# One inference step of a hybrid encoder layer: the delta rule's slot in another order on four engines

## The chip, the core and the metric
The kernel runs on one core of a Trainium2 chip. The metric is the device time of one execution in microseconds. The core's engines run side by side and meet at semaphores: TensorE (PE in rows; PEld is its weight load), VectorE (DVE), ScalarE (ACT), GpSimd (POOL) and SyncE (SP), which issues most of the DMA transfers. All data are float32.

## The reference
One layer for 1024 new frames and for 32 frames of a running stream: a normalised input times one projection matrix; its columns go to a gated delta rule with 8 heads of width 128 and to a latent attention; both results go through one output projection and a final norm. The part that matters here is the delta rule, a recurrence over frames:

```
S_t = e^{g_t} S_{t-1} + beta_t k_t (v_t - e^{g_t} S_{t-1}^T k_t)^T
o_t = S_t^T q_t / sqrt(128)
```

The reference evaluates it in blocks: within a block a lower triangular matrix `L` (products of the keys, times the decay) is inverted, and the state `S` is carried from block to block. `o` is then normalised by the root of its mean square and multiplied by a gate.

## The kernel before
The stages stand one behind another: the projection, the delta rule (`delta_rule`, tiles named `gdn_`), the attention, and the output projection. The delta rule works on 9 chunks of 128 frames (the ninth is the running stream), all 8 heads at once, each phase in two halves `g` of four heads.

The inverse of I + L is built in levels. Blocks of 16 x 16 are inverted by substitution on VectorE: `substitute(c, rows)` (L877, L879) does for each row 1 to 15 a product `m` and a sum `x`, each waiting for the one before. Its input `Lrep` is the chunk's diagonal blocks, each copied to 16 partitions. They get there through memory: SyncE's `bounce(c)` (L642, L645) waits for the second half of `L`, writes eight blocks to a scratch tensor, waits for them, and reads the scratch back in one copy of 1 MB whose outermost dimension is the 8 blocks. ScalarE spreads the result into the block diagonal `Y` (`expand`, L721). Two doubling levels on TensorE (X, P4, Y4, X4 and P5, Y5, X5) and a corner (P6, Y6) complete the inverse. `C4` and `C5` are GpSimd's masked copies of `L` for the levels.

A slot `c` is one turn of all engines, and in it they work on several chunks: kS, qS, y, dS and Ay (state and output) of chunk c; X to Y6 of chunk c+1; the transposes qT and kT, the decay D and the keys' products G of chunk c+2; the output's transpose oT of chunk c-1. `each_slot` runs c from -2 to 9. Every engine's order in a slot is written out by hand in its own `slot` function, and a `Ledger` counts what each has done, so that another engine can wait for an item by its name. The eight PSUM banks are four pairs, handed to the phases in the order of `PHASES`: a phase waits until its pair's earlier user, four phases back, has been read (`FREED`).

Names on VectorE: `R` (L889) is kS's part, the right side from which TensorE computes y. `sse` is the sum of squares of q and k; GpSimd takes its power, `rs` (L698); from that come five small instructions on 128 x 8 numbers, `kb`, `nlam`, `nle`, `sqc` and `sq2` (`coefficients`, L849 to L856). `qe` and `o` (L897, L915) are the two parts of the output, `S` (L908) the new state from GpSimd's decayed copy `Sd`, and `L` (L867, tile `gdn_lmat`) the product of G and ScalarE's `dLb`, which is the decay scaled by `nlam` (L784). `var` is the output's mean square, from ScalarE's squares `osq`; GpSimd's power of it, `orms`, gives `orr`, and GpSimd scales the output by it (`on`, L685). GpSimd's `gmh` and `gml` (L678, the growth products) are D's inputs.

Of the kernel before, what the change touches and what calls it, by code (L numbers as in the profile page):

```python
# [5 lines left out]
F32 = mybir.dt.float32  # L6
# [10 lines left out]
EPS = 1e-6  # L17
# [503 lines left out]
def delta_rule(nc, a, d, cols, ident, out, g_all, g_hi, g_lo, beta, eg, egl, edl):  # L521
# [4 lines left out]
    with ExitStack() as ctx:  # L526
# [44 lines left out]
        POOL = Ledger(s, "pool", early=["gmh", "gml", "rs"], solve=["C4", "C5"], state=["Sd", "orms"], tail=["on", "mix_lo"])  # L571
# [20 lines left out]
        PHASES = ["kS", "qT", "kT", "qS", "y", "D", "dS", "G", "Ay", "oT", "X", "P4_", "Y4_", "X4_", "P5_", "vT", "Y5_", "X5_", "A", "P6", "aT", "Y6"]  # L592
# [68 lines left out]
        @block.gpsimd  # L661
        def _(pool):
            pool.memset(mhalf[:], -0.5).then_inc(set_up, 1)
            pool.memset(S[:, 0], 0.0).then_inc(set_up, 1)
            pool.wait_ge(set_up, 2)
            pool.wait_ge(consts_in, 16 * CONSTS)

            def mask(c, k, name, C):

                if k == 0:  # L670
                    DVE.wait(pool, c, "L1")
                PE.wait(pool, c - 1, f"P{4 + k}_1")
                POOL.done(pool.tensor_tensor(C[:], lmat[:, c % 2], level[:, k:k + 1, :].to_broadcast(full), ALU.mult), c, name)

            def growth(c, name, gm, g):

                PE.wait(pool, c - 1, "D1")
                POOL.done(pool.tensor_tensor(gm[:], lower[:, None, :].to_broadcast(full), g[:, c, :, None].to_broadcast(full), ALU.mult), c, name)  # L678

            def slot(c, live):  # L680
                if live(c + 1):
                    mask(c + 1, 0, "C4", C4)
                if live(c - 1):
                    DVE.wait(pool, c - 1, "orr")
                    POOL.done(pool.tensor_tensor(o[:, (c - 1) % 2], o[:, (c - 1) % 2], orr[:, :, None].to_broadcast(full), ALU.mult), c - 1, "on")  # L685
                if live(c + 2):
                    growth(c + 2, "gmh", gm_hi, g_hi[:].bitcast(F32))
                    growth(c + 2, "gml", gm_lo, g_lo[:])
                if c + 3 == LAST:

                    PE.wait(pool, LAST - 3, "qS1")
                    pool.memset(qkv[:, LAST % 3, :, DEC:], 0.0).then_inc(sample_padded, 1)
                if live(c):
                    DVE.wait(pool, c - 1, "S1")
                    POOL.done(pool.tensor_tensor(Sd[:], S[:, stream(c)], egl[:, c, :, None].to_broadcast(full), ALU.mult), c, "Sd")
                if live(c + 2):
                    DVE.wait(pool, c + 2, "sse")
                    POOL.done(pool.tensor_tensor(rs[:], sse[:], mhalf[:], ALU.pow), c + 2, "rs")  # L698
                if live(c + 1):
                    mask(c + 1, 1, "C5", C5)  # L700
                if live(c - 1):
                    ACTS.wait(pool, c - 1, "mix_hi")
                    POOL.done(pool.tensor_tensor(mix_lo[:, (c - 1) % 2], mix[:], mix_hi[:, (c - 1) % 2].bitcast(F32), ALU.subtract), c - 1, "mix_lo")
                if live(c):
                    DVE.wait(pool, c, "var")
                    POOL.done(pool.tensor_tensor(orr[:], var[:], mhalf[:, 0:HEADS], ALU.pow), c, "orms")

            each_slot(slot)

        @block.scalar  # L710
        def _(act):
# [54 lines left out]
            def slot(c, live):  # L766
# [6 lines left out]
                if live(c + 2):  # L773
                    DVE.wait(act, c, "aI1")
                    for g in G2:
                        PE.wait(act, c + 2, f"D{g}")
                        ACTS.done(act.activation(dL[:, (c + 2) % 2, half(g)], bank(at("D", c + 2, g)), ACT.Exp), c + 2, f"dL{g}")
                    DVE.wait(act, c + 2, "nlam")
                    DVE.wait(act, c + 1, "L1")
                    for g in G2:  # L780
                        ACTS.wait(act, c + 2, f"dL{g}")
                        for h in range(HF):
                            k = HF * g + h
                            last = act.activation(dLb[:, k], dL[:, (c + 2) % 2, k], ACT.Copy, scale=nlam[:, k:k + 1])  # L784
                        ACTS.done(last, c + 2, f"dLb{g}")
                if live(c + 1):
                    expand(c + 1)
# [6 lines left out]
                if live(c + 1):  # L794
                    PE.wait(act, c, "Y6")
                    evacuate(c + 1, "X", X)
# [5 lines left out]
                if live(c + 1):  # L802
                    PE.wait(act, c, "X5_1")
                    evacuate(c + 1, "P4_", pc)
# [23 lines left out]
        def _(dve):  # L828
# [51 lines left out]

            def slot(c, live):
                if live(c):
# [41 lines left out]
                if live(c):  # L924
                    ACTS.wait(dve, c, "osq")
                    DVE.done(dve.tensor_tensor(var[:], oss[:], sq2[:, c], ALU.mult), c, "var0")
                    own(c, "var0")
                    DVE.done(dve.tensor_scalar(var[:], var[:], EPS, None, ALU.add), c, "var")
# [18 lines left out]
        def _(pe):  # L947
# [39 lines left out]
            def slot(c, live):  # L987
# [1130 lines left out]
```

## Time and profile before
| | us |
|---|---|
| median of three runs | 2587.37 (2584.19 to 2587.85) |
| profiled execution | 2585.61, of which its span 2583.8 |
| TensorE busy in the span | 2347.6 (91%) |
| VectorE, ScalarE, GpSimd busy | 1051.7, 746.8, 463.0 |
| delta rule, from its first instruction to the next stage's first matmul | 1191 to 1637 |

The page's busy time is a mean over stages with different limits: TensorE is almost always busy in the projection and the output projection, and less so in the delta rule, whose engines hand work to each other several times in a slot. What limits that stage is read from the timeline of its slots: each row has a start, a length, the engine, the line and tiles, and behind it, in brackets, how long the engine had been idle and what ended that.

### The profile page before, as it was taken

The page shows a single profiled execution, that of the slowest core. Times are in us where ns is not written, and L with a number is a line of the kernel's source. Part 1 is how long each engine was busy: PE and PEld are TensorE (multiplying, and loading weights), DVE is VectorE, ACT ScalarE, POOL GpSimd, SP SyncE. Part 2 cuts the span into 40 slices and gives each one's busy share as a digit, 9 for nine tenths or more (in the row PEclk, how much of TensorE's full clock was granted, in tenths as well). Part 3 has the DMA queues.
Part 4 walks back from the last instruction along what each step waited for, and adds up shares of the span by engine and source line. Part 5 has one row for each costly group of instructions (what it writes and reads, how often), then busy time and mean ns, then how long its engine had stood idle before and what let it go on. Part 6 is the DMA issues. An engine that isn't in the chain of part 4 may idle for free. (4 is left out here: it accounts for less than half of the span.)

```text
span 2583.8 us, 37042 instructions
## 1 busy us (share of the span) xinstructions
PE 2347.6 (91%) x15280; PEld 2250.8 (87%) x15280; DVE 1051.7 (41%) x1743; ACT 746.8 (29%) x1860; POOL 463.0 (18%) x287
## 2 busy tenths in 40 slices
PE   6899999999999999995587878698999995999997
PEld 5899999999999999995587877597887874999997
DVE  3321345555545111110456565464444542334343
ACT  4111011111111111103456553323344341343343
POOL 1111222222212211112243543110000000111111
PEclk8999999999999999997799989799999998999999
DMA  5222122222222221213444422534222117858564
GB/s 159 71 75 75 50 75 75 66 67 66 75 75 75 75 75 60 74 50 93 88 91 94 108 51 60 172 125 116 58 59 88 56 43 244 248 144 253 150 186 128
DMA packets 328557, 257.72 MB, mean 100 GB/s; under 512 B 32533, under 2 KB 308326, under 8 KB 323942
## 3 DMA queue, kind: packets, MB, share of 16 engines
q1 hardware_dynamic: 300582, 219.33, 30.4%
q10 hardware_dynamic: 27808, 36.03, 3.8%
q8 instruction: 122, 2.00, 0.3%
q14 instruction: 45, 0.37, 0.0%
HBM read 192.42 MB, written 62.91 MB: 99 GB/s over the span
## 5 line engine op out<-in xcount | busy, mean ns | idle before, releaser
L457 PE MATMUL proj_acc<-proj_hn_hi,proj_w_hi 128*128 128x352 f32 (+1 forms) x2352 | 763.3, 325 | 7.0 <-DVE proj_hn_lo L338 6.0
L457 PE MATMUL proj_acc<-proj_hn_lo,proj_w_hi 128*128 128x352 f32 (+1 forms) x2352 | 755.6, 321 | 0.0
L457 PE MATMUL proj_acc<-proj_hn_hi,proj_w_lo 128*128 128x352 f32 (+1 forms) x2352 | 755.2, 321 | 0.0
L457 PEld LDWEIGHTS proj_acc<-proj_hn_hi,proj_w_hi 128*128 128x128 f32 (+1 forms) x2352 | 440.4, 187 | 8.8 <-issue 6.7
L457 PEld LDWEIGHTS proj_acc<-proj_hn_lo,proj_w_hi 128*128 128x128 f32 (+1 forms) x2352 | 441.3, 188 | 0.6
L457 PEld LDWEIGHTS proj_acc<-proj_hn_hi,proj_w_lo 128*128 128x128 f32 (+1 forms) x2352 | 440.1, 187 | 0.9
L2052 PE MATMUL mixo_acc<-mixo_m_hi,mixo_w_hi 128*128 128x384 f32 (+1 forms) x768 | 253.0, 329 | 31.6 <-DMA mixo_m_lo<-scratch_mix 21.6
L218 POOL TENSOR_TENSOR proj_w_raw<-proj_w_raw,all_cols 128x2048 f32<-128x2048 f32 (+1 forms) x49 | 175.7, 3586 | 420.3 <-DMA proj_w_raw<-in_w_in 420.3
L2052 PE MATMUL mixo_acc<-mixo_m_hi,mixo_w_lo 128*128 128x384 f32 (+1 forms) x768 | 248.7, 324 | 0.0
L2052 PE MATMUL mixo_acc<-mixo_m_lo,mixo_w_hi 128*128 128x384 f32 (+1 forms) x768 | 248.4, 323 | 0.0
L369 DVE TENSOR_TENSOR proj_act_out<-proj_acc,proj_rstd_b 128x352 f32<-128x352 f32 (+1 forms) x75 | 39.1, 524 | 365.9 <-PE proj_acc L457 353.4
L1990 DVE TENSOR_TENSOR mixo_w_lo<-mixo_w_raw,mixo_w_hi 128x2048 fp32r<-128x2048 f32 x48 | 110.0, 2292 | 175.2 <-ACT mixo_w_hi L1956 175.2
L343 DVE TENSOR_TENSOR proj_w_lo<-proj_w_raw,proj_w_hi 128x2048 fp32r<-128x2048 f32 (+1 forms) x49 | 111.5, 2276 | 162.1 <-ACT proj_w_hi L264 162.1
L2052 PEld LDWEIGHTS mixo_acc<-mixo_m_hi,mixo_w_hi 128*128 128x128 f32 x768 | 145.6, 190 | 34.1 <-DVE mixo_w_lo L1990 26.8
L380 DVE SCALAR_TENSOR_TENSOR proj_act_out<-proj_pre,all_cols,proj_act_out 128x1059 f32<-128x1059 f32 x72 | 172.7, 2399 | 2.5
L287 ACT ACTIVATE proj_act_out<-proj_act_out 128x1059 f32<-128x1059 f32 x24 | 26.2, 1090 | 474.6 <-DVE proj_act_out L380 474.6
L2052 PEld LDWEIGHTS mixo_acc<-mixo_m_lo,mixo_w_hi 128*128 128x128 f32 x768 | 145.9, 190 | 0.0
L2052 PEld LDWEIGHTS mixo_acc<-mixo_m_hi,mixo_w_lo 128*128 128x128 f32 x768 | 145.7, 190 | 0.0
L264 ACT CAST proj_w_hi<-proj_w_raw 128x2048 fp32r<-128x2048 f32 (+1 forms) x49 | 92.9, 1896 | 124.6 <-DVE proj_act_out L369 94.1
L365 DVE TENSOR_TENSOR proj_pre<-proj_acc,proj_rstd_b 128x352 f32<-128x352 f32 (+1 forms) x96 | 39.1, 429 | 182.4 <-PE proj_acc L457 179.9
L291 ACT ACTIVATE proj_act_out<-proj_act_out 128x1056 f32<-128x1056 f32 x16 | 17.4, 1087 | 305.0 <-DVE proj_act_out L369 305.0
L1956 ACT CAST mixo_w_hi<-mixo_w_raw 128x2048 fp32r<-128x2048 f32 x48 | 90.9, 1893 | 31.9 <-DMA mixo_w_raw<-in_w_out 31.7
(285 smaller groups left out, 3573.7 us busy)
## 6 DMA issues: line engine op xcount, KB each, us to landing
proj_w_raw<-in_w_in SPq DMA_DIRECT2D x48, 1024.0 KB, 5.7
mixo_w_raw<-in_w_out SPq DMA_DIRECT2D x48, 1024.0 KB, 6.1
scratch_qkv<-proj_act_out ACTq DMA_DIRECT2D x24, 529.5 KB, 2.8
gdn_qkv<-scratch_qkv SPq DMA_DIRECT2D x8, 1536.0 KB, 8.3
gdn_Lrep<-scratch_blocks SPq DMA_DIRECT2D x9, 1024.0 KB
scratch_gate<-proj_act_out ACTq DMA_DIRECT2D x16, 528.0 KB, 2.7
mixo_y<-in_x_prompt SPq DMA_DIRECT2D x8, 1024.0 KB, 9.1
out_y_prompt<-mixo_y SPq DMA_DIRECT2D x8, 1024.0 KB, 5.2
```

The source lines that it names most:

```text
L218: POOL.done(pool.tensor_tensor(w_raw[:, :, 0:n], w_raw[:, :, 0:n], cols[:, 0, R_LN:R_LN + KT][:, :, None].to_broadcast([P, KT, n]), ALU.mu ...
L264: ACTS.done(act.copy(w_hi[:, t % 2, :, 0:n], w_raw[:, :, 0:n]), t, "hi")
L287: ACTS.done(act.activation(act_out[:, b], act_out[:, b], ACT.Silu), j, "silu")
L291: ACTS.done(act.activation(act_out[:, b, 0:T], act_out[:, b, 0:T], ACT.Silu), QKV_TILES + j, "silu")
L343: DVE.done(dve.tensor_tensor(w_lo[:, t % 2, :, 0:n], w_raw[:, :, 0:n], w_hi[:, t % 2, :, 0:n].bitcast(F32), ALU.subtract), t, "lo")
L365: last = dve.tensor_tensor(pre[:, b, first + shift:end + shift], acc[b][c][:, first - NW * c:end - NW * c], rstd_b[:, first:end], ALU.mult)
L369: last = dve.tensor_tensor(act_out[0:n, b, cut(c)], acc[b][c][0:n, 0:NW], rstd_b[0:n, cut(c)], ALU.mult)
L380: DVE.done(dve.scalar_tensor_tensor(y, pre[:, b, n:n + CONV], w[n], y, ALU.mult, ALU.add), j, f"c{n}")
L457: last = pe.matmul(acc[b][c][0:n, 0:NW], w[:, b, k, 0:n], h[:, k, cut(c)], start=(k == 0 and i == 0), stop=(k == KT - 1 and i == 2))
L1956: ACTS.done(act.copy(w_hi[:, i % 2], w_raw[:, i % 2]), i, "hi")
L1990: DVE.done(dve.tensor_tensor(w_lo[:, i % 2], w_raw[:, i % 2], w_hi[:, i % 2].bitcast(F32), ALU.subtract), i, "lo")
L2052: last = pe.matmul(acc[i % 4][:, 0:n], w[:, i % 2, k], h[:, g % 2, k, 0:n], start=(k == 0 and x == 0), stop=(k == KT - 1 and x == 2))
```

## The change
Only the order inside a slot changes, on four engines, with what the order needs. No arithmetic is added or taken away.

- VectorE: the whole substitution of chunk c+1 stands at the head of the slot; R, `sse` and `qe` follow; the coefficients of c+2, which stood between the halves of the substitution, come behind; `o` now stands before L; `var` moves between the adds of the first and of the second level.
- GpSimd: the slot begins with `rs`, then `on` (which also waits for the substitution's last sum), C5 and the growth products, now of chunk c+3 instead of c+2 (chunk 0's stand ahead of the first slot); `Sd` is made for chunk c+1 at the end of chunk c's slot; C4 of chunk c+2 comes last. `Sd` gets a counter of its own.
- ScalarE: `expand` goes ahead of `dLb`, and the copies of X and P4 go ahead of `osq`.
- TensorE: G goes ahead of dS, and with it the pairs of banks shift: X now takes the pair that L has to free.

The diff, cut to its core:

```diff
-        PHASES = ["kS", "qT", "kT", "qS", "y", "D", "dS", "G", "Ay", "oT", "X", "P4_", ...]
+        PHASES = ["kS", "qT", "kT", "qS", "y", "D", "G", "dS", "Ay", "oT", "X", "P4_", ...]
...
             def slot(c, live):                      # GpSimd
-                if live(c + 1):
-                    mask(c + 1, 0, "C4", C4)
...
+                if live(c - 1):
+                    DVE.wait(pool, c - 1, "orr")
+                    if live(c + 1):
+                        DVE.wait(pool, c + 1, f"x{BASE - 1}")
...
+                if live(c + 3):
+                    both(c + 3)
...
+                if live(c + 2):
+                    mask(c + 2, 0, "C4", C4)
+
+            both(0)
             each_slot(slot)
...
+                if live(c + 1):                     # ScalarE
+                    expand(c + 1)
+                if live(c + 2):
                     DVE.wait(act, c + 2, "nlam")
                     DVE.wait(act, c + 1, "L1")
...
             def slot(c, live):                      # VectorE
+                if live(c + 1):
+                    substitute(c + 1, range(1, BASE))
                 if live(c):
-                    POOL.wait(dve, c, "Sd") if c == 0 else None
                     for g in G2:
                         PE.wait(dve, c, f"kS{g}")
...
-                if live(c + 1):
-                    substitute(c + 1, range(1, BASE // 2))
                 if live(c + 2):
                     coefficients(c + 2)
-                if live(c + 1):
-                    substitute(c + 1, range(BASE // 2, BASE))
                 if live(c):
+                    POOL.wait(dve, c, "Sd")
                     for g in G2:
                         PE.wait(dve, c, f"dS{g}")
...
-                if live(c + 2):
-                    lower_products(c + 2)
-                if live(c):
                     for g in G2:
                         PE.wait(dve, c, f"Ay{g}")
...
+                if live(c + 2):
+                    lower_products(c + 2)
```

VectorE before, in the middle of the slot of chunk 0: the coefficients (`gdn_kb` to `gdn_sq`) stand between the seventh and the eighth row of the substitution (`gdn_prod`, `gdn_x`).

```order
L877 TENSOR_TENSOR gdn_prod<-gdn_Lrep,gdn_x 128x8x7 [waits gdn_dve_base]
L879 TENSOR_REDUCE gdn_x<-gdn_prod 128x8 [waits gdn_dve_base]
L849 TENSOR_TENSOR gdn_kb<-gdn_rs,gates_beta 128x8 [waits gdn_pool_early]
L851 SCALAR_TENSOR_TENSOR gdn_nlam<-gdn_rs,gdn_kb 128x8 [waits gdn_dve_coefs]
L853 TENSOR_TENSOR gdn_nle<-gdn_nlam,gates_eg 128x8 [waits gdn_dve_coefs]
L854 TENSOR_SCALAR gdn_sqc<-gdn_rs 128x8
L856 SCALAR_TENSOR_TENSOR gdn_sq<-gdn_sqc 128x8 [waits gdn_dve_coefs]
L877 TENSOR_TENSOR gdn_prod<-gdn_Lrep,gdn_x 128x8x8 [waits gdn_dve_base]
```

VectorE now, from the last row of the substitution to the coefficients of the same slot:

```order
L884 TENSOR_TENSOR gdn_prod<-gdn_Lrep,gdn_x 128x8x15 [waits gdn_dve_base]
L886 TENSOR_REDUCE gdn_x<-gdn_prod 128x8 [waits gdn_dve_base]
L903 SCALAR_TENSOR_TENSOR gdn_R<-gdn_b,gdn_nle,gdn_R 128x128 [waits gdn_act_solve,gdn_pe_state]
L903 SCALAR_TENSOR_TENSOR gdn_R<-gdn_b,gdn_nle,gdn_R 128x128 x3
L903 SCALAR_TENSOR_TENSOR gdn_R<-gdn_b,gdn_nle,gdn_R 128x128 [waits gdn_act_solve,gdn_pe_state]
L903 SCALAR_TENSOR_TENSOR gdn_R<-gdn_b,gdn_nle,gdn_R 128x128 x3
L852 TENSOR_SCALAR gdn_sse<-gdn_ssq 128x16 [waits gdn_act_early]
L911 TENSOR_TENSOR gdn_o<-gdn_b,gates_eg 128x512 [waits gdn_pe_state] x2
L856 TENSOR_TENSOR gdn_kb<-gdn_rs,gates_beta 128x8 [waits gdn_pool_early]
L858 SCALAR_TENSOR_TENSOR gdn_nlam<-gdn_rs,gdn_kb 128x8 [waits gdn_dve_coefs]
```

R, which stood a whole slot's head before the substitution, now stands behind its last sum, and `sse` and the coefficients with it.

VectorE before, behind the substitution, a slot later (`gdn_lmat` is L, `gdn_o` the output, `gdn_mix` the gated output of the chunk before):

```order
L879 TENSOR_REDUCE gdn_x<-gdn_prod 128x8 [waits gdn_dve_base]
L908 TENSOR_TENSOR gdn_S<-gdn_Sd,gdn_b 128x512 [waits gdn_pool_state,gdn_pe_state] x2
L867 TENSOR_TENSOR gdn_lmat<-gdn_b,gdn_dLb 128x512 [waits gdn_pe_solve,gdn_pool_solve,gdn_blocks_out,gdn_act_early,gdn_pe_early]
L867 TENSOR_TENSOR gdn_lmat<-gdn_b,gdn_dLb 128x512 [waits gdn_act_early,gdn_pe_early]
L915 TENSOR_TENSOR gdn_o<-gdn_o,gdn_b 128x512 [waits gdn_dve_state,gdn_pe_state] x2
```

VectorE now, behind the coefficients:

```order
L863 SCALAR_TENSOR_TENSOR gdn_sq<-gdn_sqc 128x8 [waits gdn_dve_coefs]
L918 TENSOR_TENSOR gdn_S<-gdn_Sd,gdn_b 128x512 [waits gdn_pe_state,gdn_pool_decayed]
L918 TENSOR_TENSOR gdn_S<-gdn_Sd,gdn_b 128x512 [waits gdn_pe_state]
L922 TENSOR_TENSOR gdn_o<-gdn_o,gdn_b 128x512 [waits gdn_dve_state,gdn_pe_state] x2
L874 TENSOR_TENSOR gdn_lmat<-gdn_b,gdn_dLb 128x512 [waits gdn_pe_solve,gdn_pool_solve,gdn_blocks_out,gdn_act_early,gdn_pe_early]
L874 TENSOR_TENSOR gdn_lmat<-gdn_b,gdn_dLb 128x512 [waits gdn_act_early,gdn_pe_early]
```

L stands behind both halves of `o`, and the last thing before S is no longer the substitution but the coefficients.

GpSimd before, one turn (`gdn_C4` and `gdn_C5` are the masked copies, `gdn_orr` the power of var):

```order
L673 TENSOR_TENSOR gdn_C4<-gdn_lmat,gdn_level 128x1024 [waits gdn_pe_solve,gdn_dve_lmat]
L685 TENSOR_TENSOR gdn_o<-gdn_o,gdn_orr 128x1024 [waits gdn_dve_scale]
L678 TENSOR_TENSOR gdn_gm_hi<-gdn_lower,gates_g_hi 128x1024 [waits gdn_pe_early]
L678 TENSOR_TENSOR gdn_gm_lo<-gdn_lower,gates_g_lo 128x1024 [waits gdn_pe_early]
L695 TENSOR_TENSOR gdn_Sd<-gdn_S,gates_egl 128x1024 [waits gdn_dve_state]
L698 TENSOR_TENSOR gdn_rs<-gdn_sse,gdn_mhalf 128x16 [waits gdn_dve_early]
L673 TENSOR_TENSOR gdn_C5<-gdn_lmat,gdn_level 128x1024 [waits gdn_pe_solve]
L703 TENSOR_TENSOR gdn_mix_lo<-gdn_mix,gdn_mix_hi 128x1024 [waits gdn_act_tail]
L706 TENSOR_TENSOR gdn_orr<-gdn_var,gdn_mhalf 128x8 [waits gdn_dve_state]
```

GpSimd now, one turn:

```order
L687 TENSOR_TENSOR gdn_rs<-gdn_sse,gdn_mhalf 128x16 [waits gdn_dve_early]
L692 TENSOR_TENSOR gdn_o<-gdn_o,gdn_orr 128x1024 [waits gdn_dve_base,gdn_dve_scale]
L673 TENSOR_TENSOR gdn_C5<-gdn_lmat,gdn_level 128x1024 [waits gdn_pe_solve]
L678 TENSOR_TENSOR gdn_gm_hi<-gdn_lower,gates_g_hi 128x1024 [waits gdn_pe_early]
L678 TENSOR_TENSOR gdn_gm_lo<-gdn_lower,gates_g_lo 128x1024 [waits gdn_pe_early]
L703 TENSOR_TENSOR gdn_Sd<-gdn_S,gates_egl 128x1024 [waits gdn_dve_state]
L706 TENSOR_TENSOR gdn_mix_lo<-gdn_mix,gdn_mix_hi 128x1024 [waits gdn_act_tail]
L709 TENSOR_TENSOR gdn_orr<-gdn_var,gdn_mhalf 128x8 [waits gdn_dve_state]
L673 TENSOR_TENSOR gdn_C4<-gdn_lmat,gdn_level 128x1024 [waits gdn_pe_solve,gdn_dve_lmat]
```

The scaling of the output, C5 and the two growth products now stand directly behind `rs`; before, only C5 did.

## Rows read from the trace of the kernel before

**Rows 1.** Busy time by stretch: length, busy time (instructions) by engine, clock, DMA share, GB/s.
```profile
1270.00:1598.00 328.00, 274.34 (x2303) 263.35 (x2301) 195.57 (x526) 180.94 (x708) 137.25 (x66) 0.93 0.36 81
```

**Rows 2.** Timeline of TensorE, slot of chunk 4: y, dS, oT, X, P4, Y4; then kS, y.
```profile
1441.43 1.95 PE L970 MATMUL gdn_b<-gdn_R,gdn_Y 128*128 128x128 f32 x16
...
1445.51 2.05 PE L970 MATMUL gdn_b<-gdn_y,gdn_kd 128*128 128x128 f32 x16 [0.74 <-ACT gdn_y L758]
...
1450.97 1.04 PE L976 MATMUL gdn_b<-all_ident,gdn_o 128*128 128x128 f32 x8
1457.08 1.97 PE L976 MATMUL gdn_b<-all_ident,gdn_Y 128*128 128x128 f32 x8 [5.07 <-ACT gdn_Y L721]
1458.84 3.34 PE L970 MATMUL gdn_b<-gdn_Y,gdn_C 128*128 128x128 f32 x16
1463.08 2.02 PE L970 MATMUL gdn_b<-gdn_pc,gdn_X 128*128 128x128 f32 x16 [0.90 <-ACT gdn_pc L758]
...
1478.01 2.05 PE L970 MATMUL gdn_b<-gdn_S,gdn_qkv 128*128 128x128 f32 x16
...
1483.43 1.95 PE L970 MATMUL gdn_b<-gdn_R,gdn_Y 128*128 128x128 f32 x16
```

**Rows 3.** Timeline of TensorE: y of chunks 0 and 7, kS of chunk 8.
```profile
1274.67 1.95 PE L970 MATMUL gdn_b<-gdn_R,gdn_Y 128*128 128x128 f32 x16
...
1567.02 1.95 PE L970 MATMUL gdn_b<-gdn_R,gdn_Y 128*128 128x128 f32 x16
...
1597.96 3.84 PE L970 MATMUL gdn_b<-gdn_S,gdn_qkv 128*128 128x128 f32 x32
```

**Rows 4.** Busy time by stretch, around the start of X in chunk 3's slot.
```profile
1414.00:1416.00 2.00, 0.93 (x5) 0.93 (x6) 2.00 (x4) 1.02 (x4) 0.00 (x0) 0.50 0.00 0
```

**Rows 5.** Timeline of VectorE: substitution of chunk 0, coefficients within it, L of chunk 1.
```profile
1238.86 0.17 DVE L877 TENSOR_TENSOR gdn_prod<-gdn_Lrep,gdn_x 128x8 f32<-128x8 f32 x1 [16.41 <-DMA gdn_Lrep<-scratch_blocks]
...
1241.96 0.16 DVE L849 TENSOR_TENSOR gdn_kb<-gdn_rs,gates_beta 128x8 f32<-128x8 f32 x1
...
1242.72 0.22 DVE L877 TENSOR_TENSOR gdn_prod<-gdn_Lrep,gdn_x 128x64 f32<-128x64 f32 x1
...
1247.05 0.29 DVE L879 TENSOR_REDUCE gdn_x<-gdn_prod 128x8 f32<-128x128 f32 x1
1247.25 1.28 DVE L867 TENSOR_TENSOR gdn_lmat<-gdn_b,gdn_dLb 128x512 f32<-128x512 f32 x2
```

**Rows 6.** Timeline of SyncE: the copy of chunk 0; blocks and copy of chunk 5.
```profile
1224.61 0.67 SPq L645 DMA_DIRECT2D gdn_Lrep<-scratch_blocks  x1
...
1414.96 5.07 SPq L642 DMA_DIRECT2D scratch_blocks<-gdn_lmat  x8
1421.29 0.62 SPq L645 DMA_DIRECT2D gdn_Lrep<-scratch_blocks  x1
```

**Rows 7.** DMA packets by size, in 1431 to 1432 and in 1434 to 1435.
```profile
DMA packets 18, 0.15 MB, mean 147 GB/s; under 512 B 0, under 2 KB 0, under 8 KB 0
...
DMA packets 252, 0.13 MB, mean 125 GB/s; under 512 B 7, under 2 KB 252, under 8 KB 252
```

**Rows 8.** Timeline of ScalarE: the scaling dLb.
```profile
1407.55 2.44 ACT L784 ACTIVATE gdn_dLb<-gdn_dL,gdn_nlam 128x128 f32<-128x128 f32 x8 [2.63 <-DVE gdn_nlam L851]
```

**Rows 9.** Timeline of VectorE: R of chunk 4, and kb in chunk 5's slot.
```profile
1437.20 2.16 DVE L889 SCALAR_TENSOR_TENSOR gdn_R<-gdn_b,gdn_nle,gdn_R 128x128 f32<-128x128 f32 x8 [3.49 <-PE gdn_b L970]
...
1490.49 2.25 DVE L849 TENSOR_TENSOR gdn_kb<-gdn_rs,gates_beta 128x8 f32<-128x8 f32 x1
```

**Rows 10.** Timeline of GpSimd: output's scaling, a growth product; power rs and C5.
```profile
1433.79 1.90 POOL L685 TENSOR_TENSOR gdn_o<-gdn_o,gdn_orr 128x1024 f32<-128x1024 f32 x1 [6.94 <-DVE gdn_orr L942]
...
1437.50 1.90 POOL L678 TENSOR_TENSOR gdn_gm_lo<-gdn_lower,gates_g_lo 128x1024 fp32r<-128x1024 f32 x1
...
1487.49 2.90 POOL L698 TENSOR_TENSOR gdn_rs<-gdn_sse,gdn_mhalf 128x16 f32<-128x16 f32 x1
1490.36 2.36 POOL L673 TENSOR_TENSOR gdn_C<-gdn_lmat,gdn_level 128x1024 f32<-128x1024 f32 x1
```

More of the change, by code:

```diff
@@ L570, in delta_rule @@
                      state=two("R", "qe", "S", "o") + ["var0", "var"], scale=["orr"], tail=two("mix"))
-        POOL = Ledger(s, "pool", early=["gmh", "gml", "rs"], solve=["C4", "C5"], state=["Sd", "orms"], tail=["on", "mix_lo"])
+        POOL = Ledger(s, "pool", early=["gmh", "gml", "rs"], solve=["C4", "C5"], decayed=["Sd"], state=["orms"], tail=["on", "mix_lo"])
         consts_in, set_up, rounded, sample_padded, ssm_out = (
@@ L678, in growth, with both @@
                 POOL.done(pool.tensor_tensor(gm[:], lower[:, None, :].to_broadcast(full), g[:, c, :, None].to_broadcast(full), ALU.mult), c, name)
+            def both(c):
+                growth(c, "gmh", gm_hi, g_hi[:].bitcast(F32))
+                growth(c, "gml", gm_lo, g_lo[:])
             def slot(c, live):
-                if live(c + 1):
-                    mask(c + 1, 0, "C4", C4)
+                if live(c + 2):
+                    DVE.wait(pool, c + 2, "sse")
+                    POOL.done(pool.tensor_tensor(rs[:], sse[:], mhalf[:], ALU.pow), c + 2, "rs")
                 if live(c - 1):
                     DVE.wait(pool, c - 1, "orr")
+                    if live(c + 1):
+                        DVE.wait(pool, c + 1, f"x{BASE - 1}")
                     POOL.done(pool.tensor_tensor(o[:, (c - 1) % 2], o[:, (c - 1) % 2], orr[:, :, None].to_broadcast(full), ALU.mult), c - 1, "on")
-                if live(c + 2):
-                    growth(c + 2, "gmh", gm_hi, g_hi[:].bitcast(F32))
-                    growth(c + 2, "gml", gm_lo, g_lo[:])
+                if live(c + 1):
+                    mask(c + 1, 1, "C5", C5)
+                if live(c + 3):
+                    both(c + 3)
                 if c + 3 == LAST:
@@ L692, in slot @@
                     pool.memset(qkv[:, LAST % 3, :, DEC:], 0.0).then_inc(sample_padded, 1)
-                if live(c):
[L694 to L698, printed above, removed]
                 if live(c + 1):
-                    mask(c + 1, 1, "C5", C5)
+                    DVE.wait(pool, c, "S1")
+                    POOL.done(pool.tensor_tensor(Sd[:], S[:, stream(c + 1)], egl[:, c + 1, :, None].to_broadcast(full), ALU.mult), c + 1, "Sd")
                 if live(c - 1):
@@ L786, in slot @@
                 if live(c + 1):
-                    expand(c + 1)
+                    PE.wait(act, c, "Y6")
+                    evacuate(c + 1, "X", X)
+                    PE.wait(act, c, "X5_1")
+                    evacuate(c + 1, "P4_", pc)
                 if live(c):
@@ L802, in slot @@
                 if live(c + 1):
-                    PE.wait(act, c, "X5_1")
-                    evacuate(c + 1, "P4_", pc)
                     PE.wait(act, c + 1, "X4_1")
@@ L879, in substitute, with variance @@
                     DVE.done(dve.tensor_reduce(x[:, :, i:i + 1].rearrange("p h o -> p (h o)"), prod[:, :, AT[i]:AT[i] + i + 1], AX.X, ALU.add), c, f"x{i}")
+            def variance(c):
+                ACTS.wait(dve, c, "osq")
+                DVE.done(dve.tensor_tensor(var[:], oss[:], sq2[:, c], ALU.mult), c, "var0")
+                own(c, "var0")
+                DVE.done(dve.tensor_scalar(var[:], var[:], EPS, None, ALU.add), c, "var")
             def slot(c, live):
+                if live(c + 1):
+                    substitute(c + 1, range(1, BASE))
                 if live(c):
-                    POOL.wait(dve, c, "Sd") if c == 0 else None
                     for g in G2:
@@ L923, in slot @@
                                                           gate[:, (c - 1) % 2, half(g)], ALU.mult, ALU.mult), c - 1, f"mix{g}")
[L924 to L928, printed above, removed]
                 if live(c + 1):
@@ L932, in slot @@
                     add(c + 1, "X4_", X)
+                if live(c):
+                    variance(c)
+                if live(c + 1):
                     add(c + 1, "Y5_", Y[:, (c + 1) % 2], "Y4_")
@@ L1013, in slot @@
                         PE.done(pe.matmul(bank(at("D", f, g)), ident_r[:], neg_r[:, None, :].to_broadcast([P, HF, P]), start=False, stop=True), f, f"D{g}")
+                if far:
+                    for g in G2:
+                        heads("G", f, part(f, 1), part(f, 1), g)
                 if now:
```

12 lines of the change are left out of this document (2 added, 10 removed).

## The prediction
> **What bounds the kernel now.** I read the page first, then the table of busy time by stage, then TensorE's timeline through the delta rule, and from each of its idle gaps the engine that ended it. The stage takes 328 us of the span for seven full slots and a short one [rows 1]; TensorE is busy 274 of them, and the stages on either side are not touched. A slot (chunk 4) is 42.0 us, y to y, 1441.43 to 1483.43 [rows 2]. In it TensorE waits 0.74 us before dS for y's copy, 5.07 before X for the expansion of VectorE's substitution, and 0.90 before Y4. After the 5 us wait the granted clock is at the lower level [rows 4]: X and P4 take 6.0 us less 0.90 waited = 5.1, where 24 passes at the rate of kS, the transposes and qS (48 in 5.42) take 2.7. So the gap costs 5.1 + 2.4 us. All waits and cold passes gone, a slot would be about 33 us. The reader is to see that the substitution's end is what TensorE waits for, not its own work.
>
> **What a slot's loop becomes.** I measure from s, the start of a substitution.
> - The 30 instructions take 1238.86 to 1247.34, less 0.76 for the coefficients between the halves: 7.7 us [rows 5].
> - R stands behind them now: eight instructions in 2.16 [rows 9]. y's first half needs four of them: y starts at s + 8.85.
> - From y to the end of Ay TensorE needs 1441.43 to 1450.97 less the 0.74 waited = 8.8 [rows 2]; G ahead of dS hides y's copy, which is that 0.74. TensorE has by then waited since qS, some 5 us (the loop of 40.7 below less 33 of work and 2.2 of cold passes), about the gap after which the clock was low, so y and D run cold: 2.4 less 0.2 that y's second half would wait for R anyway. Ay ends at s + 19.85.
> - o then needs 0.65 for its second half and L, now behind o, 1.28 [rows 5]: L is done at s + 21.8.
> - The next substitution needs that L back through memory. From the first block's issue to the copy's issue is 1414.96 to 1421.29 = 6.3; from issue to landing 1224.61 to 1238.86 = 14.25 in the only place where VectorE waits for it [rows 5, 6]. In a full slot the copy's large packets still run in 1431 to 1432, and in 1434 only small ones are left, those of the gate's load behind it [rows 7]: at least 10.7. I take 12.6, between the ends: 18.9 from L to the next s.
>
> Before, this loop was slack, since L followed the substitution at once. Now kS's part, y, D, G, dS, Ay and o lie between them, and the loop is 21.8 + 18.9 = 40.7 us if nothing else is late. That alone is 1.1 less than the present mean slot, (1567.02 - 1274.67)/7 = 41.8 [rows 3]; the expected 5.1 + 2.4 turns into a wait for the copy.
>
> The Trainium skill speaks against this loop (DMA: Bandwidth & Descriptors, "Rules for kernel authors"): an access pattern whose outermost dimension is below 16 keeps the copy to that many engines, and the copy's is 8. The trace agrees in kind: 0.15 MB in the microsecond of rows 7 where it runs alone. By the page's 27 GiB/s an engine, 1 MB on 8 engines would take an estimated 4.9 us and land some 7 after its issue, and the loop would be about 35 us; the 14.25 of rows 5 and 6 decides against it.
>
> **What the moved GpSimd work does.** The row that decides the sign is kb's in chunk 5's slot: 2.25 us where it takes 0.16 elsewhere [rows 5, 9]. It waits for rs, GpSimd's power, and GpSimd goes on at once with C5, 1490.36 to 1492.72; kb, which reads two operands of SBUF, ends 0.02 us after C5 [rows 9, 10]. An instruction with one operand in PSUM is not held: R's 2.16 lies beside a growth product (1437.50 to 1439.40). Before, one such collision happened in most slots. Now rs is the first of GpSimd's slot and stands in front of four elementwise products that are all ready (o's scaling, C5, two growth products): 1.86 + 2.32 + 1.86 + 1.86 = 7.9 us without a pause [rows 10]. The five coefficient instructions come exactly there, each behind the one before. kb ends as o's scaling ends, and GpSimd has by then started C5 (its records overlap by about 0.04); nlam comes 0.06 after that end, so it is held by C5, nle by the first growth product, and the last two by the second. So: sse at s + 9.9, rs done at 13.0, coefficients done at 13.0 + 7.9 + 0.2 = 21.1. S, o and L follow in order, 1.28 or a little less each: L done at 24.8, next s at 24.8 + 18.9 = 43.7. The cold clock no longer counts in this chain. How far the holding goes is not shown: one of the five is in a row, the other four are bounded by nothing (coefficients done at 15.7, loop 40.7) and by 43.7; I take 43.7, the end to which kb's row is nearest.
>
> The Trainium skill (GPSIMD Engine Reference, "Key points") calls the shared SBUF interfaces a contention with VectorE instructions of two SBUF inputs. Read as sharing, five tiny instructions would cost about 1 us, and the loop would stay at 40.7; kb's 2.25 is a hold to the end of the other instruction, more than that sentence says.
>
> **The sum.** Start: L of chunk 0 comes later, as kb and nlam wait behind the growth products of chunk 1 that now stand in front of C4: between 0 and 3.7, I take 2.5. Its substitution starts at 1241.4 and ends at 1249.1; sse, which stood in front of the substitution, comes behind it, rs ends at 1252.2, and C5, two growth products and Sd hold the coefficients to 1260.1. L of chunk 1 is done at 1261.5, where it was at 1248.5 [rows 5]; +18.9 gives s at 1280.4 and y of chunk 0 at 1289.3: 14.6 late against 1274.67 [rows 3]. Seven loops follow: the first without o's scaling 41.8, five of 43.7, the last without growth products 40.7 (S waits for dS there): 301.0 against 292.35, +8.7. The last stretch, y of chunk 7 to kS of chunk 8, is 30.94 now [rows 3]. Chunk 4's 36.58 from y to kS less its waits 6.71, cold 2.4 and D and G 3.2 is 24.3, plus 2.2 cold at y: 26.5, -4.4. Together 14.6 + 8.7 - 4.4 = +18.9 us.
>
> The rest costs nothing. The scaling on ScalarE takes 2.44 [rows 8] after nlam (s + 17.3), ended by 19.8, before L's turn at 23.5; without the hold it would end near o. X's bank is now freed by L, so TensorE waits there instead of for the expansion, about 3.5 us, out of the 10 that it has over. osq moves behind P4's copy and var waits behind mix_lo's 2.3, both off the loop. Sd is made a slot early and is done before S asks. The gate's load queues behind the copy as before; the mixed output's copies go out as the copy ends.
>
> The profiled execution took 2585.61 us, 1.8 under the median of the three runs, 2587.37, and inside them. On the median: 2587.4 + 18.9 = 2606.
>
> **Rivals.**
> 1. Only kb is held; nlam and the rest come through. For it: in rows 10 and 9 kb ends at the boundary, where GpSimd too must start anew. Against: nlam would have to start within the next 0.1 us. Loop 40.7, y of chunk 0 10.0 late: 10.0 + 7 x 40.7 - 292.35 - 4.4 = -1.9, 2585.
> 2. Every second one is held: coefficients done at 19.1, loop 41.7 six times and 40.7 once, start 11.3 late: 11.3 - 1.5 - 4.4 = +5.4, 2593.
> 3. Faster: no hold and the copy lands at its lower end, 10.7. The loop is 38.8: 1.9 less in each of the seven and once at the start, -1.9 - 15.2 = -17, 2570. The point is a landing under about 12.2 us after issue with the coefficients done by s + 18.6, when S and o follow dS and Ay unheld. For it: the large packets end between 1432 and 1434; against: 14.25.
> 4. The hold, and a copy as slow as 14.25: 1.65 more, eight times: +32, 2619.
>
> **How the numbers follow.** Forecast 0.48 (its own range 2600 to 2612, from the start's 2.5 and the copy's landing by half a microsecond either way), rival 1 0.15, rival 2 0.17, rival 3 0.13, rival 4 0.07. The range 2582 to 2616 holds all but rivals 3 and 4, that is 0.8. A run of this kernel can tell about 0.2%, 5.2 us, from no change. Slower than that: the forecast, rival 4 and half of rival 2 (it lies on the bound), 0.63; faster: rival 3 and a sliver of rival 1, 0.14; within: 0.23.
>
> **What would show it.** In the profile after: the first product of each substitution waits for the copy of the blocks (now it does once); the mean distance of y from y is 43 to 44 where it was 41.8, and y of chunk 0 lies at about 1289. kb, nlam, nle and sq show 1.5 to 2.3 us each, ending with GpSimd's records. TensorE's idle time moves from X, before which it waits for L, to y, before which it waits for R, and the clock is low at y. Wrong in the first step: the substitution waits for nothing, or for TensorE. Wrong in the second: nlam at 0.17. If the slot fell to 35 us, the copy's landing was misread.

## The result, and the profile after
The changed kernel takes 2610.97 us (median of four, 2607.92 to 2614.41) against 2587.61 (2584.19 to 2588.18): a ratio of 1.0092, 95% interval 1.0077 to 1.0106. Its profiled execution took 2609.33 us, of which 2607.5 is the span.

I walk through one ordinary slot, that of chunk 3. TensorE first: start, length, engine, line, operation, tiles, and in brackets the idle time and what ended it. The first row is y, the last is y of the next slot.

```profile
1424.59 3.53 PE L977 MATMUL gdn_b<-gdn_R,gdn_Y 128*128 128x128 f32 x16 [4.04 <-DVE gdn_R L903]
...
1429.34 1.95 PE L977 MATMUL gdn_b<-gdn_qkv 128*128 128x128 f32 x16
1431.13 1.95 PE L977 MATMUL gdn_b<-gdn_y,gdn_kd 128*128 128x128 f32 x16
1432.91 1.95 PE L977 MATMUL gdn_b<-gdn_y,gdn_aT 128*128 128x128 f32 x16
1434.70 1.04 PE L983 MATMUL gdn_b<-all_ident,gdn_o 128*128 128x128 f32 x8
1439.80 1.94 PE L983 MATMUL gdn_b<-all_ident,gdn_Y 128*128 128x128 f32 x8 [4.06 <-DVE gdn_lmat L874]
1441.53 3.52 PE L977 MATMUL gdn_b<-gdn_Y,gdn_C 128*128 128x128 f32 x16
...
1468.88 3.56 PE L977 MATMUL gdn_b<-gdn_R,gdn_Y 128*128 128x128 f32 x16 [3.49 <-DVE gdn_R L903]
```

The wait of 0.74 before dS and the one of 5.07 for the expansion [rows 2] are gone. In their place stand 4.04 before y, for R, and 4.06 before X, for L. The slot is 44.3 us, y to y, where an ordinary one was 42.0.

VectorE in that slot: the first product of the substitution, the coefficients with what follows, and the first product of the next.

```profile
1415.55 0.17 DVE L884 TENSOR_TENSOR gdn_prod<-gdn_Lrep,gdn_x 128x8 f32<-128x8 f32 x1 [2.89 <-DMA gdn_Lrep<-scratch_blocks]
...
1428.57 1.85 DVE L856 TENSOR_TENSOR gdn_kb<-gdn_rs,gates_beta 128x8 f32<-128x8 f32 x1 [1.83 <-POOL gdn_rs L687]
1430.45 2.29 DVE L858 SCALAR_TENSOR_TENSOR gdn_nlam<-gdn_rs,gdn_kb 128x8 f32<-128x8 f32 x1
1432.78 1.82 DVE L860 TENSOR_TENSOR gdn_nle<-gdn_nlam,gates_eg 128x8 f32<-128x8 f32 x1
1434.52 1.93 DVE L861 TENSOR_SCALAR gdn_sqc<-gdn_rs 128x8 f32<-128x8 f32 x1
1436.49 0.17 DVE L863 SCALAR_TENSOR_TENSOR gdn_sq<-gdn_sqc 128x8 f32<-128x8 f32 x1
1436.58 1.28 DVE L918 TENSOR_TENSOR gdn_S<-gdn_Sd,gdn_b 128x512 f32<-128x512 f32 x2
1437.77 1.28 DVE L922 TENSOR_TENSOR gdn_o<-gdn_o,gdn_b 128x512 f32<-128x512 f32 x2
1438.97 1.28 DVE L874 TENSOR_TENSOR gdn_lmat<-gdn_b,gdn_dLb 128x512 f32<-128x512 f32 x2
...
1459.85 0.17 DVE L884 TENSOR_TENSOR gdn_prod<-gdn_Lrep,gdn_x 128x8 f32<-128x8 f32 x1 [2.34 <-DMA gdn_Lrep<-scratch_blocks]
```

GpSimd beside it, from rs to the second growth product:

```profile
1425.63 2.91 POOL L687 TENSOR_TENSOR gdn_rs<-gdn_sse,gdn_mhalf 128x16 f32<-128x16 f32 x1 [15.02 <-DVE gdn_sse L852]
1428.50 1.90 POOL L692 TENSOR_TENSOR gdn_o<-gdn_o,gdn_orr 128x1024 f32<-128x1024 f32 x1
1430.36 2.37 POOL L673 TENSOR_TENSOR gdn_C<-gdn_lmat,gdn_level 128x1024 f32<-128x1024 f32 x1
1432.67 1.91 POOL L678 TENSOR_TENSOR gdn_gm_hi<-gdn_lower,gates_g_hi 128x1024 fp32r<-128x1024 f32 x1
1434.52 1.91 POOL L678 TENSOR_TENSOR gdn_gm_lo<-gdn_lower,gates_g_lo 128x1024 fp32r<-128x1024 f32 x1
```

Read the two side by side. kb ends at 1430.42, with the output's scaling (1430.40); nlam at 1432.74, with C5 (1432.73); nle and sqc at 1434.60 and 1436.45, with the growth products (1434.58, 1436.43). sq, for which no GpSimd product is left, takes 0.17. In two other slots sqc starts 0.01 to 0.02 ahead of its growth product, takes 0.16, and sq is held in its place, so the sum is the same. dS had been finished for 3.5 us when S could start.

SyncE closes the loop: eight blocks, then the copy.

```profile
1440.28 5.07 SPq L642 DMA_DIRECT2D scratch_blocks<-gdn_lmat  x8
1446.62 0.62 SPq L645 DMA_DIRECT2D gdn_Lrep<-scratch_blocks  x1
```

The copy lands 13.2 us after its issue, where the next substitution starts. Call s the start of a substitution: the loop from s = 1415.55 is 24.7 to L's end, 6.3 for the blocks and 13.2 for the copy, together 44.3 (from unrounded starts).

### The profile page after: what moved, and what is told of

Same layout as the page of the kernel before. It is cut to its first block and busy times, and to the rows that moved or that the text cites. A ratio compares the mean times of both kernels' runs of the same rounds, so it can differ in the third digit from the quotient of the medians.

```text
span 2607.5 us, 37040 instructions
## 1 busy us (share of the span) xinstructions
PE 2357.1 (90%) x15280; PEld 2263.2 (87%) x15280; DVE 1105.5 (42%) x1743; ACT 749.9 (29%) x1860; POOL 463.2 (18%) x287
## 5 line engine op out<-in xcount | busy, mean ns | idle before, releaser
L369 DVE TENSOR_TENSOR proj_act_out<-proj_acc,proj_rstd_b 128x352 f32<-128x352 f32 (+1 forms) x75 | 39.1, 524 | 366.3 <-PE proj_acc L457 353.8
L365 DVE TENSOR_TENSOR proj_pre<-proj_acc,proj_rstd_b 128x352 f32<-128x352 f32 (+1 forms) x96 | 39.1, 429 | 182.4 <-PE proj_acc L457 179.9
L291 ACT ACTIVATE proj_act_out<-proj_act_out 128x1056 f32<-128x1056 f32 x16 | 17.4, 1087 | 305.0 <-DVE proj_act_out L369 305.0
```

Of the source, the lines that this page charges most:

```text
L365: last = dve.tensor_tensor(pre[:, b, first + shift:end + shift], acc[b][c][:, first - NW * c:end - NW * c], rstd_b[:, first:end], ALU.mult)
L369: last = dve.tensor_tensor(act_out[0:n, b, cut(c)], acc[b][c][0:n, 0:NW], rstd_b[0:n, cut(c)], ALU.mult)
```

## The experiments
s is the start of a substitution throughout.

### GpSimd waits until the coefficients are made

```diff
+                if live(c + 2):                     # GpSimd, ahead of on, C5 and growth
+                    DVE.wait(pool, c + 2, "sq2")
```

> The changed kernel, but GpSimd waits for the last of the five coefficient instructions (sq) before it starts the output's scaling, C5 and the growth products; nothing else differs. Theory (GpSimd's elementwise products hold the coefficients): kb, nlam, nle, sqc take about 0.17 us each instead of 1.82 to 2.29, the coefficients are done some 14 us after the substitution's start instead of 21, the loop is then set by dS, Ay, o and L: L done at s + 21.3, and with 6.3 for the blocks and 13.2 for the copy 40.9 instead of 44.3. Start 4.5 earlier, five held loops 3.4 to 5 shorter, one 1.2: about -25, near 2586. Rival A (the coefficients are slow in themselves, by their waits for one another): they keep 1.8 to 2.3 and the time stays at 2611. Rival B (GpSimd's work now comes too late for oT, P5 or D): TensorE waits for it and the time is 2611 or above.

Measured 2590.08 us, 1.0016 of the kernel before (1.0006 to 1.0025): 21 off the changed kernel, of the 25 expected. The coefficients of one slot on VectorE:

```profile
1411.26 0.17 DVE L858 TENSOR_TENSOR gdn_kb<-gdn_rs,gates_beta 128x8 f32<-128x8 f32 x1 [1.83 <-POOL gdn_rs L687]
1411.46 0.17 DVE L860 SCALAR_TENSOR_TENSOR gdn_nlam<-gdn_rs,gdn_kb 128x8 f32<-128x8 f32 x1
1411.66 0.17 DVE L862 TENSOR_TENSOR gdn_nle<-gdn_nlam,gates_eg 128x8 f32<-128x8 f32 x1
...
1415.24 1.51 DVE L920 TENSOR_TENSOR gdn_S<-gdn_Sd,gdn_b 128x512 f32<-128x512 f32 x2 [3.13 <-PE gdn_b L979]
```

Same instructions, same order, same waits among them: 0.17 instead of 1.82 to 2.29, so what GpSimd runs beside them made them long. S waits for dS again. Ordinary loops are 40.5 to 41.7 (40.9 expected). Those of the slots of chunks 5 and 6 are 46.3 and 43.0, which I had not foreseen. The first is taken up below; in the second L is done at s + 22.2 instead of 21.4, and the blocks take 7.9 instead of 6.3 (more on such sets in the part on the prediction). The edit removes most of the loss, and by itself no more than that.

### The copy in eight pieces, on the changed kernel and on the one before

```diff
...
-                sp.dma_start(Lrep[:], blocks_d[c % 2].rearrange("b i h k -> b (i h k)")[:, None, :]
-                             .to_broadcast([NB, BASE, BASE * HEADS * BASE])).then_inc(blocks_in, 16)
+                for b in range(NB):
+                    sp.dma_start(Lrep[BASE * b:BASE * b + BASE], blocks_d[c % 2, b:b + 1]
+                                 .to_broadcast([BASE, BASE, HEADS, BASE])).then_inc(blocks_in, 16)
...
```

The two waits for the copy, not printed here, count eight times as many landings.

> The changed kernel with the 1 MB copy of Lrep issued as eight copies of 128 KB, one for each block, whose outermost dimension on both sides is 16 instead of 8; the same bytes in the same 8 KB pieces. Theory (the loop ends in this copy, and 8 outer rows keep it to a part of the DMA engines): the last block lands some 7 to 9 us after the first issue (five of them are the eight issues) instead of 13.2, every loop is 4 to 6 us shorter, eight times: about -40, 2565 to 2580. The hold stays: coefficients done at s + 21. Rival A (the copy is limited by the memory that it reads, not by its engines): landing 13 or later, since eight issues come one after the other: 2611 to 2630. Rival B (the loop is not what sets the slot): the copy lands early and the time stays at 2611.

> The kernel before, with the same eight copies of 128 KB in place of the one of 1 MB. Theory: in the old order the copy is slack in every slot, so only the one place where VectorE waits for it, the substitution of chunk 0, comes some 5 us earlier: 2582 to 2588. Rival (the copy also sets the old slot, by its load on the DMA engines beside others): 20 us or more faster.

On the changed kernel 2585.96 us, 0.9996 of the kernel before (0.9987 to 1.0006): 25 faster than the changed kernel, though not the 40 expected. On the kernel before 2584.05, 0.9984 (0.9975 to 0.9994), as expected: the copy was slack in the old order.

The DMA engines' share (last but one number; the last is GB/s) tells why the pieces land sooner. First two microseconds in which the single copy runs alone, then two of the eight pieces, from the run with both edits:

```profile
1455.00:1457.00 2.00, 2.00 (x22) 1.88 (x21) 1.59 (x3) 0.00 (x0) 0.65 (x1) 1.00 0.48 115
```

```profile
1415.00:1417.00 2.00, 2.00 (x20) 2.00 (x20) 1.58 (x3) 0.05 (x1) 2.00 (x2) 1.00 1.00 131
```

The single copy keeps about half of the 16 engines busy, the pieces all of them, though at a rate only 1.14 times as high. The edit also puts the gate's load behind eight issues instead of one. What the 16 outer rows, the splitting and the later load give each was not run apart.

Why only 25? In some slots nothing waits for the copy any more. VectorE at the start of the substitution in the slot of chunk 4, then TensorE's X, which decides when VectorE gets there:

```profile
1438.80 0.69 DVE L947 TENSOR_TENSOR gdn_aI<-gdn_b,gdn_dL 128x512 f32<-128x512 f32 x1 [0.20 <-PE gdn_b L978]
1439.69 0.69 DVE L947 TENSOR_TENSOR gdn_aI<-gdn_b,gdn_dL 128x512 f32<-128x512 f32 x1 [0.20 <-PE gdn_b L978]
1440.30 0.16 DVE L950 TENSOR_TENSOR gdn_orr<-gdn_orr,gdn_sqc 128x8 f32<-128x8 f32 x1
1440.37 0.17 DVE L885 TENSOR_TENSOR gdn_prod<-gdn_Lrep,gdn_x 128x8 f32<-128x8 f32 x1
```

```profile
1422.95 1.94 PE L984 MATMUL gdn_b<-all_ident,gdn_Y 128*128 128x128 f32 x8 [5.21 <-DVE gdn_lmat L875]
```

There is a second loop. X waits for L to free its pair of banks, and 17.4 us later VectorE is through with the solve's last product aI, which stands in front of the next substitution. With the hold still there this loop is 24.0 (from s to X) + 17.4 = 41.4. In the changed kernel the copy hid it, with 2.34 to spare at this place: the idle time before the first product is what an earlier copy can give, and I had not read it so. Those waits after the prologue's, 5.67, 3.54, 4.83, 2.89, 2.34, 2.30, 2.37 and 4.22, sum to 28.2.

### Both edits

> The changed kernel with both edits: GpSimd waits for sq before its elementwise products, and the copy is issued as eight. Theory: the loop by the sum of its parts is 21.3 + 6.3 + 8 = 35.6, below TensorE's own work in a slot with its cold passes (44.3 less 7.5 of waits, 36.8), so TensorE bounds the slot: y to y about 37, y of chunk 0 some 10 earlier than in the changed kernel: 2611 - 10 - (306.7 - 7 x 37) = about 2553, faster than the kernel before by 1.3%. Rival (the two edits each remove the same wait): no better than the better one of them alone, some 2570 to 2580.

Measured 2562.43 us, 0.9911 of the kernel before (0.9895 to 0.9928): 48.5 off the changed kernel, where the two alone gave 20.9 and 25.0, as two terms of one chain would: each substitution waits for the copy again (1.2 to 3.5 behind the prologue, 7.5 once). It misses 2553 for two reasons. The eight pieces land 9.9 to 10.4 us after the first issue instead of 8, so the slots show loops of 37.7 to 39.1 (that of chunk 0: 21.32 to L's end, 6.35 and 10.41, 38.08 in all), and TensorE still waits 2.4 to 3.9 before y. And one slot, that of chunk 5, takes 43.8. From y of chunk 0 to y of chunk 7 this is 14.7 over the 37 a slot that I had put, while y of chunk 0 itself comes 15.1 earlier and not 10. SyncE in the long slot:

```profile
1482.95 0.38 SPq L628 DMA_DIRECT2D gdn_qkv<-scratch_qkv  x1
1483.43 6.38 SPq L642 DMA_DIRECT2D scratch_blocks<-gdn_lmat  x8
1492.75 3.57 SPq L646 DMA_DIRECT2D gdn_Lrep<-scratch_blocks  x8
```

The load of the last chunk waits for GpSimd's zeroes (which end at 1482.9) and stands ahead of the blocks in SyncE's queue; L was done at 1480.4. And with the load issued 0.5 us ahead of them the blocks take 9.3 instead of 6.3. In the changed kernel L came later than the zeroes, so the load was already out; its blocks followed 1.6 us behind it and took 6.5.

### L ahead of S and o; then the last load behind the copy

On top of both edits, on VectorE and ScalarE, and for the second kernel on SyncE:

```diff
                 if live(c + 2):                     # VectorE
                     coefficients(c + 2)
+                if live(c + 2):
+                    lower_products(c + 2)
                 if live(c):
                     POOL.wait(dve, c, "Sd")
...
-                if live(c + 2):
-                    lower_products(c + 2)
...
-                if live(c + 1):                     # ScalarE
-                    expand(c + 1)
                 if live(c + 2):
                     DVE.wait(act, c + 2, "nlam")
...
+                if live(c + 1):
+                    expand(c + 1)
...
-                if live(c + 3) and c + 3 >= 2:      # SyncE, second kernel
+                if live(c + 3) and 2 <= c + 3 < LAST:
                     load(c + 3)
                 if live(c + 2):
                     bounce(c + 2)
+                if c + 3 == LAST:
+                    load(LAST)
```

> The kernel with both edits (GpSimd waits for sq, the copy in eight), and L moved ahead of S and o on VectorE, with ScalarE's scaling dLb ahead of expand so that L's input is there. Theory (the loop from L to the substitution still sets the slot at 38.3, since TensorE idles 2.4 to 3.9 before y): nlam at s + 13.4, dL about s + 15.6, dLb to s + 18.0, L done at s + 18.9 instead of 22.2, loop 35.1 with 6.3 for the blocks and 9.9 for the copy, or TensorE's own 34 to 35: 3.2 less in eight loops, 25 in all: about 2537. Rival (TensorE's own work with its cold passes already sets the slot): no better than 2555. Rival (S and expand, now behind, come late for kS or X): TensorE waits there instead, and the time is 2560 or more.

> The same, and SyncE's load of the last chunk, which waits for GpSimd's zeroes of its padding, stands behind that slot's copy instead of ahead of its blocks. Theory: in the one slot in question (43.8 instead of 38.3 with both edits) SyncE waited for the zeroes before it could issue the blocks and the load then ran beside them; without that this slot is like the others: 5 to 6 faster than the kernel without this edit, about 2532. Rival (the slot is long because the zeroes hold Sd and with it S): no change.

Measured 2538.16 us, 0.9812 of the kernel before (0.9797 to 0.9826), close to the 2537 expected, and 2527.09, 0.9767 (0.9751 to 0.9784), 11 less where 5 to 6 were expected. The second is the best version I ran. The long slot took 43.0 without the last load's edit and 34.3 with it, 8.7 less, and the slot behind it gave another 1.9. TensorE's busy time in seven slots (length, then busy time and instructions of TensorE, its weight loads, VectorE, ScalarE and GpSimd, then clock, DMA share, GB/s), first in the changed kernel, then in the best:

```profile
1291.40:1598.09 306.69, 252.97 (x2035) 245.06 (x2035) 216.49 (x468) 164.50 (x624) 128.04 (x61) 0.89 0.37 81
```

```profile
1277.87:1515.18 237.31, 227.49 (x2034) 220.60 (x2035) 172.36 (x468) 164.09 (x635) 128.13 (x61) 1.00 0.56 111
```

33.9 us a slot, and the only wait left in an ordinary one is the 1.06 before y:

```profile
1413.13 2.16 PE L982 MATMUL gdn_b<-gdn_R,gdn_Y 128*128 128x128 f32 x16 [1.06 <-DVE gdn_R L908]
```

VectorE's first product in that slot no longer waits for the copy, nor does any behind the prologue:

```profile
1404.11 0.17 DVE L889 TENSOR_TENSOR gdn_prod<-gdn_Lrep,gdn_x 128x8 f32<-128x8 f32 x1
```

So the loop through memory is now shorter than the slot, of whose 33.9 TensorE is busy 32.5. With its loop cut, the order that lost 23 us is 60 faster than the kernel before. That does not make all 60 the order's: the old order with these edits was run only with the copy in eight (3 us). It has a hold of its own, on the path that TensorE waits for. In the kernel before, one product of the substitution ends with GpSimd's C5 (1446.07 to 1448.43) in most slots, 2.05 us where it takes 0.21 in the changed kernel:

```profile
1446.44 2.05 DVE L877 TENSOR_TENSOR gdn_prod<-gdn_Lrep,gdn_x 128x48 f32<-128x48 f32 x1
```

Keeping C5 out of the old substitution is a rival that was not run; by these rows it could give at most some 14 us, an estimate (six such products and the two holds of 1.40 and 2.25 in chunk 5's slot).

### Two parts alone

L ahead of S and o, with dLb ahead of expand, on the changed kernel and nothing else; and G ahead of dS on the kernel before:

> The changed kernel with L ahead of S and o on VectorE and dLb ahead of expand on ScalarE, nothing else: GpSimd still holds the coefficients and the copy is one of 1 MB. Theory (the loop is a chain, so its terms add up): coefficients done at s + 21.1 as before, L right behind them, done at s + 22.4 instead of 24.7, loop 42.0 instead of 44.3; seven loops 2.3 shorter, the start as it is: 2611 - 16 = about 2595. Rival (L's place counts for nothing while the coefficients are held, or S and the state come late instead): 2607 to 2615.

> The kernel before with one part of the change alone: TensorE computes G ahead of dS, and the pairs of banks shift with it. Theory (what TensorE waits for in the old slot is the substitution's expansion, whose start doesn't hang on G or dS): the 0.74 before dS goes, the wait before X grows by as much, 2585 to 2590. Rival: the 0.74 is on the path, eight times: 2581. Rival (X's bank now hangs on L, which VectorE writes right behind the substitution): X waits for L, some 0.5 to 1 a slot, 2592 to 2596.

The first: 2597.14 us, 1.0036 of the kernel before (1.0022 to 1.005). Its sq ends and L starts in the same instant, still held:

```profile
1469.16 1.75 DVE L863 SCALAR_TENSOR_TENSOR gdn_sq<-gdn_sqc 128x8 f32<-128x8 f32 x1
1470.83 1.27 DVE L874 TENSOR_TENSOR gdn_lmat<-gdn_b,gdn_dLb 128x512 f32<-128x512 f32 x2
```

14 of the 16 expected: y of chunk 0 to y of chunk 7 is 15.2 shorter, while y of chunk 0 itself comes 2.2 later. The loop is a chain, and what stands between the coefficients and L counts nearly in full. The second: 2587.62 us, 0.9999 (0.999 to 1.0009). The 0.74 is gone, the wait for the expansion has grown by 1.0:

```profile
1446.61 1.95 PE L970 MATMUL gdn_b<-gdn_y,gdn_kd 128*128 128x128 f32 x16
...
1457.31 1.97 PE L976 MATMUL gdn_b<-all_ident,gdn_Y 128*128 128x128 f32 x8 [6.08 <-ACT gdn_Y L721]
```

## Why the prediction was right
- **The substitution leaves TensorE's path, the copy enters it.** Right: each substitution's first product waits for the copy (nine of nine, 2.3 to 5.7 after the prologue), and X no longer waits for the expansion. The experiments on the copy show it as a cause: 25 us on the changed kernel, 3 on the old one.
- **The hold of the coefficients**, the term that decided the sign. Right, and to the end that I took: in the five slots that were priced with it four of five are held and one is free (I had put the last two under one product), L done at s + 24.7 (24.8 forecast). Removing GpSimd's work beside them gives 21 us back. Rivals 1 and 2 (one or every second held) fall; rival 4's 14.25 for the copy was reached only in the prologue (14.66), and rival 3's 10.7 never.
- **The copy's landing**, 12.6 in the sum: 13.2 in ordinary slots, 0.6 short in each. In the slots of chunks 1 and 2 the blocks took 7.9 and 7.1 instead of 6.3 as well, and these loops are 45.9 and 45.2. Seven loops came to 306.7 against the 301.0 of the sum: the seven landings (12.85 to 13.5) are 4.0 over it, the two slow sets of blocks 2.3, the rest 0.6 under. The way of L through memory is the term that was too small, and the trace of before could have told. Its lower bound of 10.7 left out 1432 to 1434 [rows 7]: of the packets that start in 1433 to 1434 three are still large (the last line below this list), which makes it 11.7 at least, and the middle of 11.7 and 14.25 is 13.0. And three of the nine sets of blocks there took 7.1 to 7.3, not 6.3.
- **The slow sets of blocks.** The ten traces hold 90 sets. In 26 of them a packet of 16 KB on the queue that the page names "q8 instruction" starts within 5.9 us of the first block's issue: these took 6.6 to 8.4, the two above among them. Of the other 64, 61 took 6.3 to 6.6, and the three others, 7.7 to 9.3, were issued 0.5 us behind the load of the last chunk. No run took these packets away, so the cause is not shown.
- **The start**: y of chunk 0 at 1291.40, 16.7 late where 14.6 was forecast. Of the 2.1, 1.6 are the landing of the first two copies (14.7 and 13.8), the rest the first L and R.
- **The last stretch**, y of chunk 7 to kS of chunk 8: 25.7 against 30.94 [rows 3], -5.2 where -4.4 stood.
- **Together** +16.7 + 14.3 - 5.2 = 25.8 up to kS of chunk 8. 2.1 are given back behind it, since the spans differ by 23.7: nearly all of it in the attention's first matmuls (tile lat_b), where 24 passes took 9.97 before and take 9.12 now, and 8 passes 1.97 at a granted clock of 0.50 and 1.09 at 1.00. The forecast was 18.9. The miss of some 4.8 is what +2.1, +5.7, -0.8 and -2.1 leave; that the last came to its help was luck.
- **The cold clock at y**: right in kind, its size too large. y takes 3.5 instead of 1.95, D is at the higher rate again (0.39 a product), so 1.6 and not 2.4. That X and P4 run cold as well, now behind the wait for L, I had not said (1.94 and 3.52, the granted clock of 1440 to 1442 is 0.50). It cost nothing here, as the solve ended 2.3 us ahead of the copy, and would have cost as soon as the copy was faster.
- **X's bank** was priced at nothing "out of the 10 that it has over". On the loop it had only the 2.3 of the wait for the copy; the run with eight pieces found that.

Three starts that the sums above use, and the packets of 1433 to 1434 in the kernel before. In the changed kernel y of chunk 0, y of chunk 7 and kS of chunk 8:

```profile
1291.40 3.56 PE L977 MATMUL gdn_b<-gdn_R,gdn_Y 128*128 128x128 f32 x16 [6.75 <-DVE gdn_R L903]
...
1598.09 3.75 PE L977 MATMUL gdn_b<-gdn_R,gdn_Y 128*128 128x128 f32 x16 [7.07 <-issue]
...
1623.81 3.84 PE L977 MATMUL gdn_b<-gdn_S,gdn_qkv 128*128 128x128 f32 x32
```

```profile
DMA packets 215, 0.13 MB, mean 131 GB/s; under 512 B 5, under 2 KB 212, under 8 KB 212
```

The Trainium skill (DMA: Bandwidth & Descriptors, "Rules for kernel authors") names an outermost dimension of 8 as a limit to that many engines. The trace agrees: the single copy keeps 0.48 of the 16 busy, the eight pieces, whose outermost dimension is 16, all of them, and these land at 9.9 to 10.4 with 3.5 to 4.1 us of it for their issues, against 13.2. The estimate of 7 us that I had worked out from the page's figure for the single copy was far from its 13.2 (the 4.9 us in it should have been 4.5, which changes nothing).

The Trainium skill's "Key points" on contention between GpSimd and VectorE (GPSIMD Engine Reference) hold here in a stronger form: the VectorE instruction ends with GpSimd's, within 0.02 us, four times in a row.

## What to carry to other kernels
When a reorder takes a producer off one engine's path, follow its result all the way round to the next turn: the sum of that loop, transfers included, is the new floor of the slot, and a copy that was free before is now in it at full length. Before making a term of a loop faster, read the idle time in front of the instruction that waits for it: that is what it can give until the next loop takes over. Keep tiny instructions of two SBUF operands on VectorE, when others wait for them, out of the time of long elementwise products on GpSimd; one wait on GpSimd's side gave back 21 us.

## What the runs showed of the hardware
- A VectorE instruction with one input tensor and a constant (sqc, a TENSOR_SCALAR of 128 x 8) can be held like those with two: 1.93 and 1.94 us in three slots of the changed kernel, and 0.16 in the two where its record starts 0.01 to 0.02 us ahead of the growth product's, as without one. In the run with the copy in eight alone it took 3.89 once (from 1501.55), to the end of a growth product and of the zeroes behind it (1505.42).
- GpSimd's power rs holds nothing of the kind: in the kernel before the substitution's products of 1487.81 to 1490.33 took 0.18 to 0.22 each inside its 2.90 us.
- o and L, which have an operand in PSUM, took their usual 1.28 for two halves beside GpSimd's Sd (1437.94 to 1439.84).
- TensorE fell to the lower of its two levels after waits of 3.5 to 4.1 us, where in the slots of the kernel before the shortest such wait was 4.7; after waits of 2.0 to 2.4 y took 3.0 to 3.7, partly or wholly at the lower rate; after 1.06 it took 2.16 and the clock stayed at 1.00.
- Eight copies of 128 KB on one queue landed 9.9 to 10.4 us after the first issue (nine times, with both edits), one of 1 MB after 13.2 (12.85 to 14.66 over nine).
